# Feed-forward stages of a two-block model: sum of squares in column tiles, last rows and next blocks interleaved, inner product split later

## The edit

In the openings the sum of squares is made with 32 columns of ones for each chunk, in four column groups of the array, into four groups of 32 partitions of one bank; VectorE copies these partial sums, and one more matmul of ones adds them, within the third block. `pe_open` makes all three products of a chunk at once and takes the first two blocks in alternating halves. The last two rows of a feed-forward, and the last two blocks of a mixer's output, are interleaved in the same way, and the residual adds move into the opening or norm that follows, between the splits of the next two blocks. In the feed-forward's loop the split of the inner product into high and low comes, on ScalarE and VectorE, after the next block's weights are split. `ffn_normed` moves to a part of the arena that nothing else uses at that time, and the loads of the weight ring wait for one half block more.

```diff
+        PAIR = [(0, 0), (1, 0), (0, 1), (1, 1)]
+
+        def act_split_half(act, first, b, j):
+            n, half = first + b, slice(512 * j, 512 * j + 512)
+            act.wait_ge(landed[n % RING], 16 * (n // RING + 1))
+            act.wait_ge((blocks_half, blocks_done)[j], n - SPLIT + 1)
+            nc.scalar.activation(WH[:, n % SPLIT, half], W[:, n % RING, half], ACT.Copy).then_inc(weights_high, 1)
+
+        def dve_split_half(dve, first, b, j):
+            n, half = first + b, slice(512 * j, 512 * j + 512)
+            dve.wait_ge(weights_high, 2 * first + PAIR.index((b, j)) + 1)
+            nc.vector.tensor_tensor(WL[:, n % SPLIT, half], W[:, n % RING, half],
+                                    WH[:, n % SPLIT, half].bitcast(F32), ALU.subtract).then_inc(weights_low, 1)
...
-        MIX_ORDER = [(0, 0), (1, 0), (0, 1), (1, 1)] + [(u, h) for u in range(2, KC) for h in range(2)]
+        MIX_ORDER = PAIR + [(u, h) for u in range(2, KC - 2) for h in range(2)] + [(KC - 2 + u, h) for u, h in PAIR]
...
+        def dve_mix_add(dve, l, x, n, u):
+            block, _ = BLOCKS["mix_out", l]
+            dve.wait_ge(blocks_done, block + u + 1)
+            nc.vector.scalar_tensor_tensor(out=x[:, u], in0=PS[:, MIX_BANKS[u % 4], 0:n], scalar=1.0, in1=x[:, u],
+                                           op0=ALU.mult, op1=ALU.add).then_inc(residual_ready, 1)
...
+        OPEN = (3, 5, 6, 8)
+
+        def sums_at(use):
+            return use + 1 + sum(o <= use for o in OPEN)
...
-        def act_norm(act, use, x, n, pending=None):
-            for k in range(KC):
+        def act_norm(act, use, x, n, first=None):
+
+            def square(k):
                 act.wait_ge(residual_ready, KC * use + k + 1)
                 nc.scalar.activation(SQ[:, k, 0:n], x[:, k], ACT.Square).then_inc(squares_ready, 1)
-                if pending and k % 4 == 3:
-                    act_split(act, pending, parts=(k // 4,))
+
+            if first is None:
+                for k in range(KC):
+                    square(k)
+            else:
+                for k in range(4):
+                    square(k)
+                act_split_half(act, first, 0, 0)
+                act_split_half(act, first, 1, 0)
+                for k in range(4, 7):
+                    square(k)
+                act_split_half(act, first, 0, 1)
+                square(7)
+                act_split_half(act, first, 1, 1)
...
-        def dve_mean(dve, use, n, bank):
-            dve.wait_ge(ssum_ready, use + 1)
-            nc.vector.tensor_scalar(RS[:, 0, 0:n], PS[:, bank, 0:n], 1.0 / D, EPS, ALU.mult, ALU.add)\
+            mm.then_inc(ssum_ready, 1)
+
+        def dve_mean(dve, use, n, bank, count=D):
+            dve.wait_ge(ssum_ready, sums_at(use))
+            nc.vector.tensor_scalar(RS[:, 0, 0:n], PS[:, bank, 0:n], 1.0 / count, EPS, ALU.mult, ALU.add)\
                 .then_inc(mean_ready, 1)
 
-        def dve_norm(dve, use, x, n, gain, dest, bank=0, pending=None):
-            if pending:
-                dve_split(dve, pending)
+        def dve_norm(dve, use, x, n, gain, dest, bank=0, add=None, first=None):
+            if add:
+                for k in range(4):
+                    add(k)
+                if first is not None:
+                    dve_split_half(dve, first, 0, 0)
+                    dve_split_half(dve, first, 1, 0)
+                for k in range(4, 7):
+                    add(k)
+                if first is not None:
+                    dve_split_half(dve, first, 0, 1)
+                add(7)
             dve_mean(dve, use, n, bank)
+            if first is not None:
+                dve_split_half(dve, first, 1, 1)
...
         def pe_open(pe, block, job, use, n, high, low, banks, sums):
-            for b in range(2):
-                for k in range(KC):
-                    if k % 4 == 0:
-                        pe.wait_ge(weights_low, 2 * (block + b) + k // 4 + 1)
-                    if b == 0:
-                        pe.wait_ge(act_high, KC * JOBS[job] + k + 1)
-                    s, cols = (block + b) % SPLIT, slice(k * P, (k + 1) * P)
-                    nc.tensor.matmul(PS[:, banks[b], 0:n], WH[:, s, cols], high[:, k, 0:n], start=(k == 0), stop=False)
-                    nc.tensor.matmul(PS[:, banks[b], 0:n], WL[:, s, cols], high[:, k, 0:n], start=False, stop=False)
-            for b in range(2):
-                pe_norm(pe, use, n, sums, range(4 * b, 4 * b + 4))
-                for k in range(KC):
+            for b, j in PAIR:
+                if use == OPEN[0]:
+                    pe_arrived(pe, block + b)
+                else:
+                    pe.wait_ge(weights_low, 2 * block + PAIR.index((b, j)) + 1)
+                for k in range(4 * j, 4 * j + 4):
                     if b == 0:
                         pe.wait_ge(act_low, KC * JOBS[job] + k + 1)
-                    s, cols = (block + b) % SPLIT, slice(k * P, (k + 1) * P)
-                    mm = nc.tensor.matmul(PS[:, banks[b], 0:n], WH[:, s, cols], low[:, k, 0:n], start=False, stop=(k == KC - 1))
-                    if k == KC // 2 - 1:
-                        mm.then_inc(blocks_half, 1)
-                mm.then_inc(blocks_done, 1)
-
-        def act_open(act, job, use, x, n, gain, high, pending):
+                    mm = pe_tile(PS[:, banks[b], 0:n], block + b, k, high[:, k, 0:n], low[:, k, 0:n], k == 0, k == KC - 1)
+                mm.then_inc(blocks_done if j else blocks_half, 1)
             for k in range(KC):
+                pe.wait_ge(squares_ready, KC * use + k + 1)
+                rows = slice(32 * (k % 4), 32 * (k % 4) + 32)
+                mm = nc.tensor.matmul(PS[rows, sums, 0:n], ONES[:, 0:32], SQ[:, k, 0:n], start=(k < 4), stop=(k >= 4))
+            mm.then_inc(ssum_ready, 1)
+
+        def pe_open_sum(pe, use, n, sums):
+            pe.wait_ge(mean_ready, sums_at(use) - 1)
+            nc.tensor.matmul(PS[:, sums, 0:n], ONES, RS[:, 1, 0:n], start=True, stop=True).then_inc(ssum_ready, 1)
+
+        def act_open(act, job, use, x, n, gain, high, first):
+
+            def part(k):
                 act.wait_ge(residual_ready, KC * use + k + 1)
                 nc.scalar.activation(high[:, k, 0:n], x[:, k], ACT.Copy, scale=gain[:, k:k + 1]).then_inc(act_high, 1)
-                if pending and k % 4 == 3:
-                    act_split(act, pending, parts=(k // 4,))
-            for k in range(KC):
+
+            def square(k):
                 nc.scalar.activation(SQ[:, k, 0:n], x[:, k], ACT.Square).then_inc(squares_ready, 1)
 
-        def dve_open(dve, job, x, n, gain, high, low, pending):
-            for k in range(KC):
-                if pending and k in (0, 2):
-                    dve_split(dve, pending, parts=(k // 2,))
+            if first is None:
+                for k in range(KC):
+                    part(k)
+                for k in range(KC):
+                    square(k)
+                return
+            for k in range(3):
+                part(k)
+                square(k)
+            act_split_half(act, first, 0, 0)
+            part(3)
+            act_split_half(act, first, 1, 0)
+            square(3)
+            for k in range(4, 7):
+                part(k)
+            act_split_half(act, first, 0, 1)
+            part(7)
+            act_split_half(act, first, 1, 1)
+            for k in range(4, KC):
+                square(k)
+
+        def dve_open(dve, job, x, n, gain, high, low, add, first):
+
+            def part(k):
                 dve.wait_ge(act_high, KC * JOBS[job] + k + 1)
                 nc.vector.scalar_tensor_tensor(out=low[:, k, 0:n], in0=x[:, k], scalar=gain[:, k:k + 1],
                                                in1=high[:, k, 0:n].bitcast(F32), op0=ALU.mult, op1=ALU.subtract).then_inc(act_low, 1)
+
+            if first is None:
+                for k in range(KC):
+                    part(k)
+                return
+            for k in range(3):
+                add(k)
+                part(k)
+            add(3)
+            dve_split_half(dve, first, 0, 0)
+            add(4)
+            dve_split_half(dve, first, 1, 0)
+            part(3)
+            add(5)
+            add(6)
+            dve_split_half(dve, first, 0, 1)
+            add(7)
+            part(4)
+            dve_split_half(dve, first, 1, 1)
+            for k in range(5, KC):
+                part(k)
+
+        def dve_partial_sums(dve, use, n, sums):
+            dve.wait_ge(ssum_ready, sums_at(use) - 1)
+            nc.vector.tensor_scalar(RS[:, 1, 0:n], PS[:, sums, 0:n], 1.0, None, ALU.mult).then_inc(mean_ready, 1)
...
-        H2_H, H2_L = parts("ffn_normed", 0, KC, S2)
+        H2_H, H2_L = parts("ffn_normed", 13 * KC * S2, KC, S2)
...
+                        if b == block + 2:
+                            pe_open_sum(pe, norm, n, FFN_OUT[use][0])
...
-            for u in range(20, 22):
-                rows(block + u, u, last=(u == 21))
-
```

(113 more changed lines are left out.)

16 lines of the change are left out of this document (6 added, 10 removed).

## The program it belongs to

```python
def rms_norm(x, gain):
    x32 = x.astype(jnp.float32)
    y = x32 * lax.rsqrt(jnp.mean(x32 * x32, axis=-1, keepdims=True) + EPS)
    return (y * gain.astype(jnp.float32)).astype(x.dtype)

...
def swiglu_ffn(h, w_in, w_out):
    gate, up = jnp.split(h @ w_in, 2, axis=-1)
    return (jax.nn.silu(gate) * up) @ w_out

...
def second_block(x, meta, ffn_norm, ffn_w_in, ffn_w_out, mix_norm, hyb_w_in, hyb_fox_bf, hyb_conv,
              hyb_a_log, hyb_dt_bias, hyb_o_gain, hyb_w_out, rwkv_mu, rwkv_w_r, rwkv_w_k, rwkv_w_v,
              rwkv_w0, rwkv_w1, rwkv_w2, rwkv_a0, rwkv_a1, rwkv_a2, rwkv_g1, rwkv_g2, rwkv_k_k,
              rwkv_k_a, rwkv_r_k, rwkv_ln_w, rwkv_ln_b, rwkv_w_o, final_norm):
    B_ = x.shape[0]
    h = jnp.concatenate([jnp.broadcast_to(meta[None], (B_, N_META, D_MODEL)).astype(x.dtype), x], axis=1)
    for layer in range(DEPTH):
        j = layer // 2
        h = h + 0.5 * swiglu_ffn(rms_norm(h, ffn_norm[layer, 0]), ffn_w_in[layer, 0], ffn_w_out[layer, 0])
        hn = rms_norm(h, mix_norm[layer])
        if layer % 2 == 0:
            h = h + hybrid_attention_mixer(hn, hyb_w_in[j], hyb_fox_bf[j], hyb_conv[j], hyb_a_log[j],
                                           hyb_dt_bias[j], hyb_o_gain[j], hyb_w_out[j])
        else:
            h = h + rwkv7_time_mix(hn, rwkv_mu[j], rwkv_w_r[j], rwkv_w_k[j], rwkv_w_v[j], rwkv_w0[j],
                                   rwkv_w1[j], rwkv_w2[j], rwkv_a0[j], rwkv_a1[j], rwkv_a2[j],
                                   rwkv_g1[j], rwkv_g2[j], rwkv_k_k[j], rwkv_k_a[j], rwkv_r_k[j],
                                   rwkv_ln_w[j], rwkv_ln_b[j], rwkv_w_o[j])
        h = h + 0.5 * swiglu_ffn(rms_norm(h, ffn_norm[layer, 1]), ffn_w_in[layer, 1], ffn_w_out[layer, 1])
    return rms_norm(h, final_norm)[:, N_META:]
```

## Baseline

| | us |
|---|---|
| median of 3 runs | 2028.14 (2028.07 to 2028.29) |
| the profiled execution's own time | 2030.0 |
| its span | 2028.1 |
| TensorE busy with matmuls | 1903.2 (94%), 17914 matmuls |
| TensorE busy with weight loads | 1813.5 (89%) |
| VectorE busy | 1277.9 (63%) |
| ScalarE busy | 1022.5 (50%) |
| mean granted TensorE clock | 0.974 of full |
| chain that ended last | TensorE 61%, VectorE 15%, issue 12%, ScalarE 10% |

### One profiled run, no edit

The page is one execution under the profiler, slowest core; times in us unless marked ns, Lnnn a source line. Parts: engine busy times, 40 slices in busy tenths (PEclk is TensorE's granted clock), DMA queues, the critical chain, the costliest instruction groups (busy, mean ns, idle before and its releaser), DMA issues.

```text
span 2028.1 us, 46186 instructions
## 1 busy us (share of the span) xinstructions
PE 1903.2 (94%) x17914; PEld 1813.5 (89%) x17914; DVE 1277.9 (63%) x2589; ACT 1022.5 (50%) x2037; POOL 25.2 (1%) x20
## 2 busy tenths in 40 slices
PE   5999998999997999999999999999989979879998
PEld 5989988989997999988889999999976878879998
DVE  4667675667675666576456664666476755466664
ACT  4555655545654554447355444554445723255443
POOL 0110000110000000000000000000000000000000
PEclk8999998999998999989999999999989989989999
DMA  6544554544553555532225555555542500025553
GB/s 232 155 138 146 156 175 127 156 140 144 158 173 115 166 171 174 170 92 90 64 65 158 174 174 176 156 168 174 175 168 64 153 5 4 3 85 169 173 175 124
DMA packets 75532, 278.13 MB, mean 137 GB/s; under 512 B 8321, under 2 KB 9601, under 8 KB 74753
## 3 DMA queue, kind: packets, MB, share of 16 engines
q1 hardware_dynamic: 75392, 276.12, 44.8%
HBM read 275.04 MB, written 1.05 MB: 136 GB/s over the span
## 4 chain that ended last, share of the span: by engine, by line
PE 61%; DVE 15%; issue 12%; ACT 10%; DVEq 1%; ACTq 1%; DMA 0%; SPq 0%
PE psum L411 15%; PE psum L413 14%; PE psum L412 14%; ACT weights_high L383 6%; DVE weights_low L392 4%; PE psum L526 2%; DVE arena L1426 2%; DVE arena L1417 2%; DVE arena L1423 2%; PE psum L2572 1%; PE psum L2555 1%; PE psum L628 1%; PE psum L1653 1%; PE psum L2569 1%; PE psum L648 1%
## 5 line engine op out<-in xcount | busy, mean ns | idle before, releaser
L392 DVE TENSOR_TENSOR weights_low<-weight_ring,weights_high 128x512 fp32r<-128x512 f32 x1016 | 679.8, 692 | 507.1 <-ACT weights_high L383 497.4
L383 ACT ACTIVATE weights_high<-weight_ring 128x512 fp32r<-128x512 f32 x1016 | 612.8, 625 | 484.2 <-PE psum L413 470.8
L411 PE MATMUL psum<-ffn_normed_high,weights_high 128*128 128x272 f32 (+1 forms) x1344 | 388.7, 289 | 4.5 <-DVE weights_low L392 3.5
L413 PE MATMUL psum<-ffn_normed_high,weights_low 128*128 128x272 f32 (+1 forms) x1344 | 385.8, 287 | 0.0
L412 PE MATMUL psum<-ffn_normed_low,weights_high 128*128 128x272 f32 (+1 forms) x1344 | 384.4, 286 | 0.0
L411 PE MATMUL psum<-first_normed_high,weights_high 128*128 128x256 f32 x1216 | 355.9, 293 | 29.5 <-DVE first_normed_low L430 17.7
L412 PE MATMUL psum<-first_normed_low,weights_high 128*128 128x256 f32 x1216 | 343.0, 282 | 0.0
L413 PE MATMUL psum<-first_normed_high,weights_low 128*128 128x256 f32 x1216 | 342.7, 282 | 0.0
L411 PEld LDWEIGHTS psum<-first_normed_high,weights_high 128*128 128x128 f32 x1216 | 233.9, 192 | 44.4 <-issue 26.7
L411 PEld LDWEIGHTS psum<-ffn_normed_high,weights_high 128*128 128x128 f32 x1344 | 253.0, 188 | 9.0 <-issue 8.9
L412 PEld LDWEIGHTS psum<-ffn_normed_low,weights_high 128*128 128x128 f32 x1344 | 253.3, 188 | 0.0
(11 more groups left out here) (422 smaller groups left out, 2989.8 us busy)
## 6 DMA issues: line engine op xcount, KB each, us to landing
weight_ring<-weights_in SPq DMA_DIRECT2D x508, 512.0 KB, 3.6
arena<-first_in SPq DMA_DIRECT2D x1, 2176.0 KB, 13.3
consts<-const_in SPq DMA_DIRECT2D x1, 1828.5 KB, 17.2
arena<-vec_in SPq DMA_DIRECT2D x1, 1536.0 KB, 9.4
arena<-vec_in SPq DMA_DIRECT2D x1, 1152.0 KB, 6.1
residual<-x_in SPq DMA_DIRECT2D x1, 1088.0 KB, 5.2
out<-normed SPq DMA_DIRECT2D x4, 256.0 KB, 2.5
vectors<-vec_in SPq DMA_DIRECT2D x1, 399.0 KB, 5.8
```

Source lines behind the costliest of these rows:

```text
L383: nc.scalar.activation(WH[:, n % SPLIT, half], W[:, n % RING, half], ACT.Copy).then_inc(weights_high, 1)
L392: nc.vector.tensor_tensor(WL[:, n % SPLIT, half], W[:, n % RING, half], WH[:, n % SPLIT, half].bitcast(F32), ALU.subtract).then_inc(weight ...
L411: nc.tensor.matmul(psum, WH[:, s, cols], high, start=start, stop=False)
L413: return nc.tensor.matmul(psum, WL[:, s, cols], high, start=False, stop=stop)
```

## Measured

Run time stayed within half a per cent, down by 0.33%.

The changed kernel took 2023.88 us (median of 14 runs, 2019.3 to 2026.21) against 2029.39 us (14 runs, 2028.07 to 2034.4): a ratio of 0.9967, 95% interval 0.9958 to 0.9975. It is faster by 0.33%, less than half of what was forecast, and outside the range. The profiled span fell from 2028.1 to 2021.9 us.

What follows compares the result with a forecast made beforehand. TensorE was taken to bound the kernel where the change acts. Gains of 2 + 3 + 7 + 4 = 16 us, less about 1.5 us for small waits, gave 2013.5 us, range 2006 to 2022 (faster 0.87, same 0.08, slower 0.05).

Steps and rivals of the forecast that it cites:

- small waits: Where two rows or blocks now need both weight slots at once: about 1.5 us lost, taken off the gains.
- hand-overs: Last two rows chunk by chunk, first adds about 5 us earlier: 2 us saved at one feed-forward hand-over, 3 us at others.
- TensorE bounds these stages: Where the change acts, three 0.12 to 0.13 us matmuls per weight chunk; only TensorE's own work and waits count.
- The loop's waits: Last feed-forward's first product: some 8 to 10 us of waits for split weights; splitting first takes 4 us back.
- The hand-over between the second and third feed-forward: Nothing hides it: TensorE idle 4.6 us, from 1280.43 to 1285.03; 2 us taken as saved.
- The openings: First opening and the two behind the mixers: 3 us saved in all, despite about 9 us work each for VectorE and ScalarE.
- way to the other side: Openings needing high and low parts early starve TensorE by 4 us more each, tiles don't overlap: about 2036 us; slower 0.05.
- The column tiles: Sum of squares in four openings: 3.7 us becomes about 0.9, 0.46 and 0.5; saves 1.8 us four times, 7 us.
- The norms before the mixers: Norms before the mixers and at the end stay, as their full-width sums follow TensorE's last row directly; no gain counted.

## Review

### Why the forecast had the right direction and over twice the size

The forecast said 16 us of gains less 1.5 us of small waits; the change gave 5.5 us in time, 6.2 us in the span and 8.3 us in the stages that it touches. The main cause of the measured outcome is the loop's order, in which ScalarE and VectorE split the next block's weights before they split the inner product into high and low: with that alone the kernel took 2018.41 us against 2030.12 (ratio 0.9946), so it is worth more than the whole change. The step that failed is above all the hand-overs (interleaved last rows and blocks, residual adds between the next splits, the new opening), which were counted as a gain of 5 us and cost 7.4 us: with the loop's order and the column tiles but without them the kernel took 2015.98 us against 2030.12 (ratio 0.9939).

In the stages touched, the loop's order gave 12.4 us where the forecast had 4, the column tiles on top of it 3.3 where it had 7, and the hand-overs -7.4 where it had 5 less 1.5. So the errors went both ways, and the right direction was luck: with the loop at the forecast 4 us, the other two as measured leave nothing (4 + 3.3 - 7.4).

**TensorE bounds these stages, right.** With the loop's order alone, the last feed-forward's first product has 172 matmuls in 20 us instead of 158, and the stage shrinks by 9.0 us.

**The loop's waits, right mechanism, too small.** The forecast counted 8 to 10 us of waits for split weights in the last feed-forward's first product and took only 4 back, with no row that would keep the rest. All of it came back: 9.0 us. Before, ScalarE waited 35.5 us in that stretch for the product it was to round, with the next block's split behind it. Putting the split first turned this into waits for the slot alone. Another 3.4 us came from first products with more columns and from the second products, which the forecast had not counted.

**The hand-over between the second and third feed-forward, misread.** The forecast took 4.6 us of idle TensorE from the chain of waits, as the chain leaves TensorE at 1280.43 and enters it again at 1285.03. But a chain leaves an engine where something else was later; the engine itself went on. In the trace before, the last matmul of the second product started at 1283.1 and the first of the opening at 1283.3, and from 1283 on there is one wait, which shows at the matmuls and, a little earlier, at the weight loads (us in total, times, longest):

```profile
PE psum L558 <- ACT ffn_normed_high L574: 0.5, 1, 0.5
```

```profile
PEld psum L558 <- issue: 0.7, 1, 0.7
```

With smaller slips around it, the opening's first 32 matmuls took 5.28 us from 1283.27 to the start of the next one, where at 0.125 us each they take 4.0. So 1.3 us was there to be had, not 4.6, and the 2 us counted as saved were more than that. The first add did come earlier with the interleaved rows, 4.7 us before the last matmul of the second product instead of 1.4, but what followed it was slower.

**The openings, wrong sign.** An opening makes the first two blocks of a feed-forward's first product, out of the residual that was just added up. The forecast did see 9 us of work each for VectorE and ScalarE, and still took 5 us of gain. The change put add, scaled copy, low part and split of each chunk in turn on two engines, each step waiting for the one just issued on the other: 1.44 us for a pair of add and part that needs 0.77. TensorE stood still twice from 1286 to 1289.3, in the third feed-forward's opening, for 1.26 and 1.10 us, with a granted clock of 0.50 behind it. With every add issued one place ahead, and the adds of chunks 4 to 7 ahead of the second halves' splits, the same instructions took 6.0 us less over all stages touched, and the kernel 2016.86 us against 2029.59. Of that, 3.2 us came in the third feed-forward's opening and first product, some 1.1 us of them (an estimate from the distances of matmuls) since the clock did not fall. The forecast's way to the other side, openings that starve TensorE by 4 us more each, had the right sign and too large a size: 2.8 us in the third feed-forward and 0.3 to 0.4 in the others. It blamed the need for low parts early; with all products of the high parts made first that stage took 140.4 us against 140.2 in the whole change, so that isn't it. With the adds ahead the hand-overs still cost 1.4 us against having none of them (14.3 us gained in the stages touched, and 15.7); the second products are 0.3 to 0.4 us longer each. Which part makes these up, the interleaved rows or the later ring loads among them, wasn't tried.

**The column tiles, right price, wrong path.** The tiles make the sum of squares in four column groups at once. Sixteen passes took 1.05 us for 3.7 us, as forecast, and the tiles do run beside each other. The Trainium skill, TensorEngine Tiling (Array Packing), Key Properties, says that different tiles can load weights and multiply in parallel; the trace agrees: the 16 passes took 1.05 us, where one full-width pass took 0.23 (1.83 us for 8). But tiles alone changed the time by a ratio of 0.9998 (0.9988 to 1.0008). In the third feed-forward TensorE's saved 2 us became a wait two blocks later and the stage took 138.5 us as before (138.4), because the start of the loop hangs on the norm factor's chain: partial sums, copy, closing sum, mean, logarithm, exponential, table load, Silu, product, and behind it the next split. With the loop's order changed, so that the split no longer stands behind the product, the tiles were worth about 3 us in four openings, not 7, and 1.8 of them in the first; why the other three gave so little wasn't traced. The forecast priced TensorE's work and did not follow what the next wait there ends on.

**The norms before the mixers, nearly right.** They were to stay; the ways to them grew by 0.5 us each. With the add of chunk 7 no longer behind a split, and the other adds ahead, this was gone (9.4 and 11.6 us, as before).

### What to carry to other kernels

- A chain of waits says when a path left an engine, not that the engine stopped: take idle time from the engine's own starts or its waits before pricing a gap.
- When two engines pass chunks to and fro, issue on each the work that the other needs next one step ahead; adding a stage between two others in program order puts a wait in every round, even if both engines have time to spare.
- Work saved on the bounding engine counts only if the next wait there comes sooner as well; here some 2 us of TensorE's work saved in each of four openings gave 1.0 us in all, against a chain that did not move, and became worth more only when a split was taken out from behind that chain.

### What the runs showed of the hardware

The load of the Silu table took 1.28 us, at 1295.76 with the tiles alone, right behind the exponential that ended at 1295.75, and the Silu started at 1297.06. The Trainium skill, ScalarE: Activation LUTs, What ACT_TABLE_LOAD costs, gives about 1283 ns for the load, with which the trace agrees, and about 1380 ns more for a drain, which the trace doesn't show in this place.

A gap of TensorE inside an opening cost twice: with the whole change TensorE started seven matmuls from 1286 to 1290 us, the granted clock fell to 0.50 (1.2 GHz), and the next eleven steps took 0.23 us each instead of 0.12 to 0.13. With the adds ahead the mean granted clock was 1.00 from 1276 to 1286 us and from 1286 to 1296 us.
